# The order of one attention step in layer 1: transposes first, then scores, then the value product

## What was changed

The step's pieces are put in another order on three engines; no instruction is added or dropped.

- TensorE: `pe_turn(cur, 1)`, and a new function `pe_over` (the modulation's matmuls, the over transpose, and their waits) come ahead of `pe_scores(far)`. The value product alone stays behind it. At the last unit the two output groups (0,1) and (1,0) move with them.
- ScalarE: `act_move(cur, 0)` comes between the exponential of side 0 and that of side 1 of `nxt`.
- VectorE: `dve_project` comes ahead of `dve_top(far)`.

```diff
-    def pe_sum(self, e, u, ada):
-        nc, n = self.nc, self.block(u) + 1
+    def pe_over(self, e, u, ada):
+
         if u:
             e.wait_ge(self.mixed, u)
         if u in self.ada_at:
             ada.pe(e, self.ada_at.index(u))
         e.wait_ge(self.inverse, u + 1)
-        nc.tensor.transpose(self.t.ps[:, 6, P:2 * P], self.over[u % 2], self.t.ident[:])
+        self.nc.tensor.transpose(self.t.ps[:, 6, P:2 * P], self.over[u % 2], self.t.ident[:])
+
+    def pe_sum(self, e, u):
+        nc, n = self.nc, self.block(u) + 1
...
@@ def pe
                 if self.U - 4 <= cur < self.U - 1:
                     self.pe_out(e, 0, 0, (range(0, 3), range(3, 6), range(6, NB))[cur - self.U + 4])
+                if len(self.groups(cur)) > 1:
+                    self.pe_turn(e, cur, 1)
+                if cur == self.U - 1:
+                    self.pe_out(e, 0, 1)
+                    self.pe_out(e, 1, 0)
+                self.pe_over(e, cur, ada)
             if far is not None:
                 self.pe_scores(e, far)
...
             if cur is not None:
-                if len(self.groups(cur)) > 1:
-                    self.pe_turn(e, cur, 1)
-                if cur == self.U - 1:
-                    self.pe_out(e, 0, 1)
-                    self.pe_out(e, 1, 0)
-                self.pe_sum(e, cur, ada)
+                self.pe_sum(e, cur)
@@ def act
             if nxt is not None:
                 self.act_exp(e, nxt, 0)
+            if cur is not None:
+                self.act_move(e, cur, 0)
+            if nxt is not None:
                 self.act_exp(e, nxt, 1)
...
-            self.act_move(e, cur, 0)
@@ def dve
+            if cur is not None and f is not None:
+                self.dve_project(e, f, 7)
             if far is not None:
                 self.dve_top(e, far)
             if cur is not None:
-                if f is not None:
-                    self.dve_project(e, f, 7)
```

## What the kernel has to compute

```python
def mla_attention(q_nope, q_rope, k_nope, k_rope, v):
    scale = (C_NOPE + C_ROPE) ** -0.5
    def block(args):                       # one block of 128 queries
        qn, qr, bi = args
        qpos = bi * Q_BLOCK + jnp.arange(Q_BLOCK)
        s = (jnp.einsum('bqhd,bkhd->bhqk', qn, k_nope)
             + jnp.einsum('bqhr,bkr->bhqk', qr, k_rope)).astype(jnp.float32) * scale
        s = jnp.where(chunk_mask(qpos, kpos), s, -jnp.inf)
        p = jax.nn.softmax(s, axis=-1)
        return jnp.einsum('bhqk,bkhd->bqhd', p.astype(v.dtype), v)
```

## The kernel as it stood

| | |
|---|---|
| median of 3 runs | 2481.01 us |
| the profiled execution | 2478.16 us, its span 2476.4 us |
| TensorE busy in the span | 2322.8 us (94%) |
| mean granted TensorE clock | 0.978 of full |
| the 64 units of layer 1's attention | about 985 to 1370 us of the span |

### Profiler output for the unedited kernel

How to read it: one execution, slowest core, us unless ns; L and a number is a source line. 1 busy time by engine, 2 the same in 40 slices (tenths; PEclk the granted TensorE clock), 3 DMA queues, 4 the chain that set the end, 5 groups by cost and what they waited for, 6 DMA issues and landing times. The chain is left out here.

```text
span 2476.4 us, 35974 instructions
## 1 busy us (share of the span) xinstructions
PE 2322.8 (94%) x13403; PEld 1809.3 (73%) x13403; DVE 1708.1 (69%) x3279; ACT 1347.4 (54%) x2173; POOL 658.6 (27%) x577
## 2 busy tenths in 40 slices
PE   7999999999998999899998989989985999999998
PEld 6687887555556987777777878767765888888886
DVE  4899995678764216666765465247756898889886
ACT  5555222455554475566564342455553878777774
POOL 2446220011100002667777300002314122112210
PEclk9999999999999999999999989989997999999999
DMA  4122214011003232223333340211126999999995
GB/s 155 32 80 70 84 35 146 21 48 52 26 26 131 82 74 73 77 81 83 90 105 97 128 145 30 103 52 35 52 85 272 396 381 383 398 389 381 383 397 176
DMA packets 163542, 362.40 MB, mean 146 GB/s; under 512 B 34976, under 2 KB 82800, under 8 KB 163372
## 3 DMA queue, kind: packets, MB, share of 16 engines
q1 hardware_dynamic: 149964, 313.80, 34.9%
q0 software_dynamic: 13104, 46.17, 6.7%
q10 hardware_dynamic: 304, 0.15, 0.0%
HBM read 326.47 MB, written 38.86 MB: 148 GB/s over the span
## 5 line engine op out<-in xcount | busy, mean ns | idle before, releaser
L1045 ACT ACTIVATE a_pT<-ps 128x512 f32<-128x512 f32 (+3 forms) x176 | 79.5, 484 | 163.7 <-PE ps L919 162.4
L3836 POOL DMA_INDIRECT out_dram<-m_q,e_token x15 | 34.0, 2267 | 446.2 <-DVE m_q L4036 446.2
L1057 ACT ACTIVATE a_p<-ps,a_stat 128x384 f32<-128x384 f32 (+7 forms) x192 | 129.0, 673 | 21.5 <-DVE a_stat L1136 15.5
L2814 ACT ACTIVATE l_lat<-ps,h_stat 128x384 f32<-128x384 f32 (+7 forms) x128 | 94.1, 740 | 76.8 <-DVE h_stat L3004 40.2
L966 PE MATMUL ps<-l_wo,a_mixT 128*128 128x512 f32 x256 | 119.7, 594 | 0.9 <-DVE a_y L2192 0.9
L2394 POOL TENSOR_TENSOR ada_acc<-ada_acc,ada_w 128x384 f32<-128x384 f32 x112 | 116.9, 1044 | 8.8
L2824 ACT ACTIVATE h_pT<-ps 128x512 f32<-128x512 f32 (+2 forms) x192 | 83.5, 489 | 59.0 <-PE ps L2697 59.0
L3658 DVE TENSOR_TENSOR x_w2l<-x_raw,x_w2h 128x4096 fp32r<-128x4096 f32 x23 | 101.8, 4425 | 18.3 <-ACT x_w2h L3650 18.3
L3658 DVE TENSOR_TENSOR x_w1l<-x_raw,x_w1h 128x4096 fp32r<-128x4096 f32 x23 | 101.8, 4425 | 15.9 <-ACT x_w1h L3650 15.9
L3650 ACT ACTIVATE x_w2h<-x_raw 128x4096 fp32r<-128x4096 f32 x24 | 87.2, 3634 | 42.5 <-PE ps L3873 36.6
L3658 DVE TENSOR_TENSOR x_w0l<-x_raw,x_w0h 128x4096 fp32r<-128x4096 f32 x23 | 101.8, 4425 | 8.1 <-ACT x_w0h L3650 7.7
(11 more groups left out here) (727 smaller groups left out, 7208.8 us busy)
## 6 DMA issues: line engine op xcount, KB each, us to landing
x_raw<-in_w_gate SPq DMA_DIRECT2D x25, 2048.0 KB, 11.4
x_raw<-in_w_down SPq DMA_DIRECT2D x24, 2048.0 KB, 10.5
x_raw<-in_w_up SPq DMA_DIRECT2D x23, 2048.0 KB, 12.2
ada_w<-in_w_ada POOLq DMA_DIRECT2D x64, 384.0 KB, 3.8
m_ufT<-in_w_up SPq DMA_DIRECT2D x9, 2048.0 KB, 12.1
m_ufT<-in_w_down SPq DMA_DIRECT2D x8, 2048.0 KB, 14.0
l_raw<-in_e_w_in SPq DMA_DIRECT2D x28, 512.0 KB, 3.8
m_ufT<-in_w_gate SPq DMA_DIRECT2D x7, 2048.0 KB, 10.4
```

Source lines behind the costliest of these rows:

```text
L1057: nc.scalar.activation(self.p[2 * (u % 2) + side][:, 0:pair.width], self.S(u, side)[:, 0:pair.width], ACT.Exp, bias=self.stat[:, 1, s], sc ...
L2814: self.nc.scalar.activation(p[:, 0:w].rearrange("p (i n) -> p i n", i=2) if w > 512 else p[:, 0:w], self.S(u, side), ACT.Exp, bias=self.st ...
```

## A guess before measuring

Bound: the loop of scores, maxima and exponentials, though TensorE is 94% busy. Six rounds +11.4, seventh +0.6, first block 4 scores +0.9, last pair 0: +12.9; clock +3; profiled 2494, median offset 2.85: 2497 us, range 2483 to 2509.

## Measured

The kernel now needs 0.7% more time.

The changed kernel took 2498.25 us (median, 2495.25 to 2500.55) beside 2482.06 us for the kernel before on the same chip: a ratio of 1.007, 95% interval 1.0057 to 1.0083. It is slower by 0.7%, as forecast (2497 us), and the profiled execution took 2495.25 us against a forecast of 2494.

The account below looks back on a forecast made before the run.

Parts of the forecast that it names:

- S4 to S5: From start of block 4's scores to start of block 5's: 6.0 us after the change, against 5.94 before.
- The switch: TensorE's tiling form: one switch saved, 0.12 us a step, only where TensorE doesn't wait anyway.
- The rival built on it, 2466: TensorE is the bound and switches decide: 7.7 us from 64 steps and the fillers' 7.3 gained; chance 10%.
- S4 to S7: From block 4's scores to block 7's: 6.0 to block 5's, then 13.9 without the modulation's matmuls, 14.5 with.
- S7 to S0: Block 7's scores to block 0's: 7.2 against 6.24 us, moves between exponentials losing 0.95 in seven rounds.
- S0 to S2: Block 0's scores to block 2's: 8.65 us against 8.95, second turn gone, over transpose and wait for `mixed` added.
- S2 to S3: Block 2's scores to block 3's: 4.5 us against 2.28, over transpose waiting for `mixed`, TensorE idle 2.4.
- S3 to S4: Block 3's scores to the next block 4's: 6.0 us against 5.98, through maxima, exponentials and moves of block 2.
- The six rounds: Stretch of six rounds: 46.8 us a round against 44.89, +11.4 in all; lower clock +3 more.
- First S4: First start of block 4's scores: waits for the moves of block 2, +0.9 us.
- The last pair of heads: Blocks 0 to 7 without fillers: three narrow waits about +1 each, less idle at block 4: 0, give or take 2.
- Clock: After the new 2.4 us idle, block 3's scores run at half clock: 1.0 us in three of six rounds, +3.

Follow-up runs that it names:

- nine dummies: Changed kernel plus nine 128x128 identity matmuls, results unread, ahead of block 1's over transpose, to fill TensorE's idle there: 2493.41 us, ratio 1.005.

## Afterwards

### Why the prediction was right, point by point

The time, the direction and the two main waits came as forecast. Several terms missed, and that they cancel is in part luck.

- *What bounds it.* Right: the loop scores, maxima, exponentials and the loop of `mixed` decide, not TensorE's 94%. The fillers' wait was VectorE's late low half, as read; with VectorE's part alone it goes and 11 us with it. The prediction took this gain for small (the wait "only changed its name"), which holds in the changed kernel for S4 to S5 alone.
- *The switch.* About right: 0.09 for row halves straight to column halves, so one of two switches is saved, as assumed. The rule it was set beside (the Trainium skill, TensorEngine Tiling (Array Packing), Tiling Modes: a change of the tiling mode drains TensorE) agrees with this row too, as the direct change is not free either. The rival built on it, 2466, fell. No run has the saved switch by itself, and where it was tried in 28 steps the second turn's wait for ScalarE's moves cost more.
- *S4 to S7.* Too long by 0.5. In S4 to S5 the "0.3 later" for VectorE's low half was wrong: at 1188.26 it was done, 0.25 us before VectorE could begin the maxima of the first half of the scores (1188.51), and the exponentials began 2.85 after S4, as before. S4 to S5 took 5.5 to 5.8 in five of seven rounds, 5.82 on the mean, not 6.0. In S5 to S7 "minus the filler's wait (0.5)" was mis-sized: VectorE's part alone takes 1.14 to 1.19 from it, or 0.51 to 0.75 with the modulation's matmuls. 13.9 and 14.5 were forecast, 13.52 to 13.61 and 14.13 to 14.17 came. Both together are 3 us too much in the sum.
- *S7 to S0.* 7.2 forecast, 7.24 measured, by the rows foretold. But the two moves are not the whole cause: without them between the exponentials the stage took 7.97, since the second turn then waits for them.
- *S0 to S2.* 8.65 forecast for a round without modulation matmuls there, 8.64 to 8.71 measured in such rounds.
- *S2 to S3.* 4.5 forecast, 4.62 measured. The loop and the size are right, the reading of it was short: the 3.93 us to `mixed` hold a split of weights of 0.81 us that the prediction didn't name. Moving it behind gave back 0.70 of the 2.22.
- *S3 to S4.* 6.0, and 0.5 on the mean for the clock, were forecast; 6.80 came. The slower scores of block 3 account for 0.59 on the mean, and without them 6.2 is left (6.09 with nine dummies), so both terms were a little small. Overlooked was the idle of 1.43 to 1.76 us ahead of block 2's over transpose, in three rounds: the prediction followed the exponentials of block 3 to S4, not `mixed` of block 1 behind the split of queries. It cost little beyond what the exponentials ask: where that wait is cut from 1.76 to 0.49, they hold S4 for 1.39 us, and S3 to S4 is no shorter (6.42 against 6.24).
- *The six rounds.* 11.4 and 3 for the clock made 14.4; measured 14.24. The misses above, opposite in sign, cancel; that the sum comes this close is luck. (In it 7 x 0.58 / 7 is 0.58 and not 0.55, which changes nothing that counts.)
- *First S4.* +0.9 forecast; from the first scores 9.26 to 10.04, +0.8.
- *The last pair of heads.* This term failed too: 0, give or take 2, was forecast, +3.3 came (38.62 to 41.96 from its first to its last scores). The better S4 came (block 3 to block 4 of this pair, 7.31 to 6.44), but the wait for VectorE's splits at block 5 grew from 1.93 to 3.65 us. They began 4.0 us after the scores of block 5, as before, but two of the three took 1.67 and 0.91 us where they had taken 0.81 and 0.28, 1.5 us more together, while GpSimd was computing in both kernels. The seventh S4 to S0 went from 26.76 to 26.28, where +0.6 was forecast.
- *Clock.* The mechanism and the place are right, also that it falls in some rounds and not in others. It was sized at 3 us; the scores of block 3 took 3.6 longer, and nine dummies put it at 4.3 at most in S3 to S4.

What stays open: why the clock fell behind 2.08 us idle in one round and not behind 2.26 in another (and behind one of two idles of 1.89), and how much of GpSimd's 16 us the kernel before has in it as well, where the small instructions are as slow.

### What to carry to other kernels

Moving a wait ahead of independent work makes everything behind it pay for whatever that wait's producer has queued before its signal; so read the producer's queue up to the signal, instruction by instruction, before moving it (here splits of 0.81 and 1.55 us that the prediction didn't name, of which the first gave back 0.70 when it was moved and the second nothing that was seen, as another wait stood close behind it). Test the parts of a reordering singly and in pairs, since one of three parts was worth -11 us and the other two +32 and +33 alone, but the whole only +16. When a forecast's sum agrees, compare the terms anyway.

### What the runs showed of the hardware that was not expected

- Some of VectorE's instructions stretch while GpSimd computes, and its smallest on the mean: the 128x2 scaling had a mean of 459 ns and 213 without GpSimd's arithmetic, the 128x128 copy 456 and 305. A 128x640 split of the mixed values took 1.67 us in one place and 0.82 there without the arithmetic, but the six 128x640 splits of weights in the order of the changed kernel kept their 0.81.
- The granted clock fell to 0.50 behind an idle of 2.08 us, and behind one of 1.79 for so long that a stretch of 3 us had a mean of 0.62, but it stayed at 1.00 behind one of 2.26. The length of the last idle alone doesn't tell.
- A 128x128 matmul of the identity in full fp32 stands as two records and took 0.23 us, 4.18 for eighteen; it had been taken for half of that from the 0.125 us of a transpose of the same size.
